# Sixteen token halves of the neighbourhood-attention output projection, worked inside latent attention

## The chip, the cores and the metric

The kernel runs on one core of one Trainium2 chip. TensorE (PE in the rows, with its weight loads as PEld), VectorE (DVE), ScalarE (ACT), GpSimd (POOL) and SyncE (SP) each work through a queue of their own in order and wait for one another on semaphores. The metric is device microseconds from one launch, the median of several runs.

## The reference, cut to what matters

The model is two layers of a diffusion step. Layer 0 mixes tokens with two attentions side by side, whose outputs are concatenated and projected once:

```python
def _even_mixer_latent(h, k_ctx, v_ctx, ckv_ctx, kr_ctx, w_in, q_norm, kv_norm, w_uq, w_ukv, rpb, w_out):
    ...
    oa = _neighbourhood_attention(qa, ka, va, k_ctx, v_ctx, rpb)
    ...
    ob = _blocked_attention(qb, kb, vb, (MLA_NOPE_DIM + MLA_ROPE_DIM) ** -0.5)
    return jnp.concatenate([oa.reshape(B, L, NA_WIDTH), ob.reshape(B, L, MLA_OUT)], axis=-1) @ w_out
...
        xs = xs + ms[:, :, 5] * ys
```

There are 640 tokens: 128 of the context stream, which attend to themselves alone, and 512 latent ones. Both attentions have 8 heads; `oa` and `ob` are 512 wide, `w_out` is 1024 by 1024. Since the projection is linear, the kernel projects `oa` and `ob` apart and adds both to `x`, scaled by the gate `mod[:, 5]`.

## The kernel before, in words

The kernel holds activations feature-major: 128 features on the partitions, 640 tokens along the free side, in KD = 8 tiles of features. A float32 product is made of three products in the fast 32-bit form: weights and activations are split into a high and a low part (`w2[:, slot, 0 or 1]`, `g2[:, k, 0 or 1]`, `h2[:, k, 0 or 1]`), and high-high, high-low and low-high are summed in PSUM. Weights come as a stream of numbered blocks of 128 by 1024 through a ring of RING = 4 raw buffers and 4 split slots: SP loads a block, ACT copies its high part (`split`, L909), DVE subtracts for the low part (`split`, L1536), TensorE uses it and raises `wt_free`. A split for block n waits until TensorE is done with block n - 4.

PSUM has eight banks of 512 columns; `pair(i)` is two of them as one tile of 640 columns, a half (HT = 320 tokens) in each.

Layer 0's mixer, in the order of TensorE:

1. Neighbourhood attention, `attend_pairs` (L2812). Its output lies in `g2`.
2. `out_proj` (L2875, called at L2942): the projection of `oa`, blocks 18 to 21 of the mixer, eight feature tiles m of 4 x 3 x 2 = 24 products of 320 columns, through all four pairs of banks. DVE adds each tile to `x` with `add_by_rows` (L1674), which also turns the latent tokens from column order into row order; tile m is written into the place that tile m - 1 was read from, so the tiles go in order.
3. The values of latent attention (`tok_tiles` at L2950, block 22), then queries and keys of four head pairs p (L2953, blocks 23 to 26). ACT copies the keys of head h into `kb[h]` (L1357, raising `mk_ev`); head 7's come out of bank pair 3, banks 6 and 7.
4. `latent_attention` (L2832): 32 units, l = 0 to 31, a unit being one head and one block of 128 latent queries against 640 keys; p, i = divmod(l, 8) gives the head pair and the place in it. In step l TensorE makes the scores of unit l + 2 (`score_mm`, plain float32, two passes), at i = 0, 3, 4 and 6 the values of two earlier units (`pair_values`), and transposes the weights of unit l (`weight_mm`, five tiles into banks 4 and 5). Scores alternate between two bank pairs, so those of l + 2 wait for the exponential of l (`s_exp`). DVE's step l is the maximum of the scores of l + 1 (`scores`), then reciprocal and scaling of unit l (`normalise`); ACT's step l is the exponential of unit l (`exp_unit`), then the copy of the transposed weights of unit l - 1 (`pt_evac`), and at i = 1 the copy of the finished head pair (`o_lat`). The context stream has steps of its own at i = 2, 5 and 7 (`ctx_score_mm`, `ctx_weight_mm`, `ctx_value_mm`) in bank 7.
5. `last_out_proj` (L2910): the projection of `ob`, blocks 27 to 30, out of `g2` again, then the norm and the next feed-forward layer.

Of the kernel before, what the change touches and what calls it, by code (L numbers as in the profile page):

```python
# [71 lines left out]
EM_PAIR = [0, 1, 3, 2, 0] + [(e - 4) % 3 for e in range(5, 14)]  # L72
V_BANK = [2, 3, 4, 5, 7]
# [177 lines left out]
def build(nc, a):  # L251
# [3 lines left out]
    with ctx:  # L255
# [140 lines left out]
        va = place("va", 6 * NLAT, at=h_at + (3 * 2 * T + 4 * (PAST + T)) * 4).rearrange("p (t c) -> p t c", t=6)  # L396
        pt_ctx = place("pt_ctx", 2 * P, at=h_at + (3 * 2 * T + 4 * (PAST + T) + 6 * NLAT) * 4)
# [94 lines left out]
        cx_mm, cx_neg, cx_exp, cx_p = sem("cx_mm"), sem("cx_neg"), sem("cx_exp"), sem("cx_p")  # L492
        cx_t, cx_ev, cx_pv, cx_low = sem("cx_t"), sem("cx_ev"), sem("cx_pv"), sem("cx_low")
# [140 lines left out]
        def pt_cols(g):  # L634

            return slice(g % 4 * P, (g % 4 + 1) * P)

# [270 lines left out]
        def _(act):  # L908
# [349 lines left out]
            def pt_evac(g, na):  # L1258
                h, b = UNITS[g]
                act.wait_ge(t_mm, g + 1)  # L1260
                if g >= 4:
                    act.wait_ge(pv_mm, NU if NU <= g < NU + 4 else g - 3)
                n = 1 if b == 0 else 3 if na else 5
                act.activation(pt[:, 0:n, pt_cols(g)],
                               turned(g)[:, 0:n * P].rearrange("p (k q) -> p k q", k=n), ACT.Copy).then_inc(t_ev, 1)

            def ctx_exp(p):
                act.wait_ge(cx_neg, p + 1)
                if p:
                    act.wait_ge(cx_t, p)  # L1270
                for v in range(2):
                    c = 4 + 2 * (p % 2) + v
                    ins = act.activation(sb3[:, v * P:(v + 1) * P], ps[:, 7, (1 + v) * P:(2 + v) * P], ACT.Exp,
# [3 lines left out]
            def ctx_evac(p):  # L1277
                act.wait_ge(cx_t, p + 1)
                if p:
                    act.wait_ge(cx_pv, p)  # L1280
                act.activation(pt_ctx, ps[:, 7, P:3 * P], ACT.Copy).then_inc(cx_ev, 1)

            def o_lat(p, cols=slice(0, NLAT), src=ps[:, 6, :]):
                act.activation(lat_of(g2[:, p, 0, :])[:, cols], src[:, cols], ACT.Copy).then_inc(o_hi, 1)
# [41 lines left out]
            for m in range(4):  # L1326
                split(n0 + 18 + m + LEAD, (n0 + 18 + m + LEAD) % RING)
# [7 lines left out]
            split(n0 + 22 + LEAD, (n0 + 22 + LEAD) % RING)  # L1335
            for t in range(6):
                if t < 5:
                    act.wait_ge(vb_mm, t + 1)
                else:
                    act.wait_ge(wt_free, done(n0 + 22))  # L1340
                act.activation(va[:, t, :], ps[:, 2 + t, :], ACT.Copy).then_inc(vb_ev, 1)

            for p in range(4):
                n = n0 + 23 + p
                split(n + LEAD, (n + LEAD) % RING)
# [7 lines left out]
                for hh in range(2):  # L1353
                    if p == 3 and hh:
# [4 lines left out]
                                   ).then_inc(mk_ev, 1)  # L1359
            for l in range(2, NL):  # L1360
# [4 lines left out]
                if i == 3:  # L1365
                    ctx_exp(p)
                if i == 6:
                    ctx_evac(p)
                if i == 0:
                    if p == 1:  # L1370
                        act.wait_ge(wt_free, done(n0 + 21))
                    act.wait_ge(cx_pv, p)
                    o_ctx(p - 1)
                if i == 1:
                    act.wait_ge(pv_mm, NU + l - 1)
                    o_lat(p - 1)
            act.wait_ge(cx_pv, 4)
            o_ctx(3)
            act.wait_ge(pv_mm, NU + NL - 2)
            o_lat(3, slice(0, 3 * P))  # L1380
            pt_evac(NU + NL - 1, False)
            act.wait_ge(pv_mm, NU + NL)
            o_lat(3, slice(3 * P, NLAT), last_out)
            for j in range(4):
                n = n0 + 27 + j
                if j < 3:
                    split(n + LEAD, (n + LEAD) % RING)
# [139 lines left out]
        def _(dve):  # L1527
# [451 lines left out]
            def last_projection(nn, n0, out_at, g, xb, l, s):  # L1979

                norm_scale(l, s)
                for j in range(4):
                    n = out_at + j
                    if j < 3:
                        split(n + LEAD)
# [147 lines left out]
            def ctx_scores(p):  # L2133
                dve.wait_ge(cx_mm, p + 1)
                dve.tensor_reduce(negmax[:, cx_cols(p)], ps[:, 7, P:3 * P].rearrange("p (v k) -> p v k", v=2), AX.X,
                                  ALU.max, negate=True).then_inc(cx_neg, 1)

            def ctx_normalise(p):
# [3 lines left out]
                both = sb3[:, 0:2 * P].rearrange("p (v k) -> p v k", v=2)  # L2142
# [3 lines left out]
            def o_lat(p, cols=slice(0, NLAT), src=ps[:, 6, :]):  # L2146
                return dve.tensor_tensor(lat_of(g2[:, p, 1, :])[:, cols], src[:, cols],
                                         lat_of(g2[:, p, 0, :])[:, cols].bitcast(fp32), ALU.subtract)

            def o_ctx(p):  # L2150
                return dve.tensor_tensor(ctx_of(g2[:, p, 1, :]), ps[:, 7, 0:P],
                                         ctx_of(g2[:, p, 0, :]).bitcast(fp32), ALU.subtract)

# [36 lines left out]
            for j in range(4):  # L2190
# [4 lines left out]
            split(n0 + 22 + LEAD)  # L2195
# [8 lines left out]
            for p in range(4):  # L2204
                split(n0 + 23 + p + LEAD)
# [13 lines left out]
            for l in range(NL):  # L2219
                p, i = divmod(l, 8)  # L2220
                if 1 < l + 1 < NL:
                    scores(NU + l + 1, False)
                normalise(NU + l)
                if i == 2:
                    ctx_scores(p)
                if i == 4:
                    ctx_normalise(p)
                if i == 0 and p:
                    dve.wait_ge(o_hi, 8 + 2 * p - 1)
                    o_ctx(p - 1).then_inc(cx_low, 1)  # L2230
                if i == 1 and p:
                    dve.wait_ge(o_hi, 8 + 2 * p)
                    o_lat(p - 1).then_inc(o_lo, 1)
            dve.wait_ge(o_hi, 15)
            o_ctx(3)
            dve.wait_ge(o_hi, 16)
            o_lat(3, slice(0, 3 * P))
            dve.wait_ge(o_hi, 17)
            o_lat(3, slice(3 * P, NLAT), last_out).then_inc(o_lo, 1)
# [146 lines left out]
        def _(pe):  # L2386
# [366 lines left out]
            def weight_mm(g, na):  # L2753

                h, b = UNITS[g]
                pe.wait_ge(s_p, g + 1)
# [584 lines left out]
```

## Time and profile before

| | |
|---|---|
| median of 3 runs | 2887.59 us (2887.43 to 2888.29) |
| profiled execution, first to last instruction | 2885.2 us, 2.4 us under that median |
| TensorE matmuls busy | 2841.8 us, 98% |
| TensorE weight loads busy | 2658.3 us, 92% |
| DVE, ACT, POOL busy | 73%, 41%, 12% |

The profiled execution shows its span; what lies around the span is the 2.4 us. A row of the timeline reads: start in us, duration in us, engine, line, operation, out <- in, shapes, count; in brackets the idle time before it and what ended it. Matmuls overlap, so a matmul's duration is longer than the distance to the next one's start, and that distance is what TensorE spends on it.

### The profile page before, as it was taken

What the parts mean: (1) busy time and instruction counts of PE and PEld (TensorE: products, weight loads), DVE (VectorE), ACT (ScalarE), POOL (GpSimd) and SP (SyncE); (2) the same over time, 40 slices, a digit from 0 to 9 for tenths busy, and PEclk for the clock granted to TensorE, in tenths of its full rate; (3) what the DMA queues carried; (4) which work ended last, traced back from release to release, by engine and by line L of the source; (5) the groups of instructions that cost most, each with busy time, mean ns of one, the idle gap of its engine ahead of it and who ended that gap; (6) DMA issues with size and microseconds to landing.
All of it is one profiled execution on the core that took longest, in us unless ns stands there. A gap on an engine that the chain in (4) does not pass through costs nothing. (4 is left out here: it accounts for less than half of the span.)

```text
span 2885.2 us, 46747 instructions
## 1 busy us (share of the span) xinstructions
PE 2841.8 (98%) x18154; PEld 2658.3 (92%) x18154; DVE 2112.8 (73%) x4053; ACT 1190.9 (41%) x2212; POOL 347.7 (12%) x436
## 2 busy tenths in 40 slices
PE   8999999999999999999999999999999999999998
PEld 5999999978789999999999998798887988999998
DVE  5898987766768989778878775755747467866856
ACT  5433535254666334356334354223233144533433
POOL 1000003120031000021000022202112033000001
PEclk9999999999999999999999999999999999999999
DMA  7544343521014433424433222324223231422221
GB/s 258 147 150 132 107 127 119 180 74 47 23 46 131 152 119 105 130 79 116 130 100 103 92 96 94 111 94 125 68 87 116 81 132 37 105 78 88 76 86 66
DMA packets 94238, 303.52 MB, mean 105 GB/s; under 512 B 10753, under 2 KB 21281, under 8 KB 93121
## 3 DMA queue, kind: packets, MB, share of 16 engines
q1 hardware_dynamic: 67328, 223.03, 23.8%
q0 software_dynamic: 21296, 63.58, 8.0%
q10 hardware_dynamic: 5392, 13.92, 1.3%
q8 instruction: 144, 2.36, 0.3%
q14 instruction: 78, 0.63, 0.1%
HBM read 285.14 MB, written 7.49 MB: 101 GB/s over the span
## 5 line engine op out<-in xcount | busy, mean ns | idle before, releaser
L2566 PE MATMUL ps<-g,w 128*128 128x320 f32 x4224 | 624.8, 308 | 0.0
L2566 PEld LDWEIGHTS ps<-g,w 128*128 128x128 f32 x4224 | 620.6, 187 | 0.8
L2533 PE MATMUL ps<-h,w 128*128 128x320 f32 x3744 | 578.3, 309 | 8.4 <-ACT swu L1022 4.6
L2533 PEld LDWEIGHTS ps<-h,w 128*128 128x128 f32 x3744 | 556.0, 188 | 10.3 <-ACT swu L1022 5.7
L2533 PE MATMUL ps<-e,w 128*128 128x320 f32 x2808 | 437.3, 309 | 0.1
L2533 PEld LDWEIGHTS ps<-e,w 128*128 128x128 f32 x2808 | 418.2, 188 | 0.4 <-DMA e<-tsum 0.4
L1541 DVE TENSOR_TENSOR w<-raw,w 128x1024 fp32r<-128x1024 f32 (+1 forms) x243 | 277.5, 1146 | 160.9 <-ACT w L915 144.7
L2714 PE MATMUL ps<-w,h 128*128 128x512 f32 x1596 | 367.4, 391 | 0.1
L2714 PEld LDWEIGHTS ps<-w,h 128*128 128x128 f32 x1596 | 298.1, 188 | 62.7 <-ACT rg L1486 1.0
L928 ACT ACTIVATE w<-w2s 128x512 fp32r<-128x512 f32 x312 | 194.1, 631 | 275.2 <-DVE w2s L1693 84.2
L915 ACT ACTIVATE w<-raw 128x1024 fp32r<-128x1024 f32 x123 | 128.9, 1061 | 264.2 <-PE ps L2400 130.9
L1720 DVE TENSOR_TENSOR w<-w2s,w 128x512 fp32r<-128x512 f32 x312 | 209.6, 684 | 3.6 <-ACT w L928 2.4
L2400 PE MATMUL ps<-h,w 128*128 128x320 f32 (+1 forms) x1344 | 204.2, 312 | 0.0
L2400 PEld LDWEIGHTS ps<-h,w 128*128 128x128 f32 x1344 | 199.0, 188 | 1.7 <-issue 1.4
L1670 DVE SCALAR_TENSOR_TENSOR x<-ps,gate,x 128x128 f32<-128x128 f32 x216 | 108.3, 545 | 125.7 <-PE ps L2566 113.2
L922 ACT ACTIVATE w<-raw 128x768 fp32r<-128x768 f32 (+1 forms) x120 | 106.0, 886 | 220.9 <-PE ps L2566 189.0
L933 ACT ACTIVATE w<-raw 128x512 fp32r<-128x512 f32 x234 | 145.0, 624 | 70.4 <-PE ps L2566 70.1
L781 POOL DMA_DIRECT2D cond<-in_ada x80 | 43.0, 538 | 920.8 <-DVE acol L1556 914.9
L733 POOL TENSOR_TENSOR tmp_q<-tmp_q 128x320 f32<-128x320 f32 (+1 forms) x72 | 79.1, 1099 | 594.9 <-ACT tmp_q L962 585.9
L2400 PE MATMUL ps<-g,w 128*128 128x320 f32 x888 | 131.4, 309 | 0.0
L2400 PEld LDWEIGHTS ps<-g,w 128*128 128x128 f32 x888 | 130.4, 188 | 0.3 <-issue 0.3
L1556 DVE CUSTOM_DVE_ANT_0 unused<-cond,crow 128x512 f32<-128x512 f32 x160 | 110.1, 688 | 9.8 <-DMA cond<-in_ada 5.3
(305 smaller groups left out, 3672.4 us busy)
## 6 DMA issues: line engine op xcount, KB each, us to landing
raw<-in_ws SPq DMA_DIRECT2D x303, 512.0 KB, 3.7
cond<-in_ada POOLq DMA_DIRECT2D x80, 512.0 KB, 3.9
raw<-in_ws SPq DMA_DIRECT2D x96, 384.0 KB, 3.1
raw<-in_ada SPq DMA_DIRECT2D x32, 512.0 KB, 3.6
cond_em<-in_ada POOLq DMA_DIRECT2D x16, 512.0 KB, 3.9
e<-tsum POOLq DMA_DIRECT2D x12, 640.0 KB, 6.3
ada<-in_ada SPq DMA_DIRECT2D x5, 1024.0 KB, 17.9
rst<-in_state ACTq DMA_DIRECT2D x4, 1024.0 KB, 4.8
```

What stands on the lines that cost most here:

```text
L915: act.activation(w2[:, slot_of(n), 0, :], raw_of("w", n), ACT.Copy).then_inc(wt_hi, 1)
L922: act.activation(w2[:, slot_of(n), 0, 0:cols], raw_of("w", n)[:, 0:cols], ACT.Copy).then_inc(wt_hi, 1)
L928: act.activation(left(q, f, m, 0), left_value(q, f, m), ACT.Copy).then_inc(left_hi, 1)
L933: act.activation(left(q, f, m, 0), quarter(b, half), ACT.Copy).then_inc(left_hi if m == 0 else wt_hi, 1)
L1541: dve.tensor_tensor(w2[:, slot, 1, 0:cols], raw_of("w", n)[:, 0:cols], w2[:, slot, 0, 0:cols].bitcast(fp32), ALU.subtract).then_inc(wt_lo, 1)
L1556: dve.tensor_tensor_reduce(at if row else spare, at, rows[:, row, c0:c1], 1.0, 0.0, ALU.mult, ALU.add, acol[:, k, to:to + 1]).then_inc(ada ...
L1670: ins = dve.scalar_tensor_tensor(part(xn[:, m, :]), part(pair(pr)), g[:, m, st:st + 1], part(xn[:, m, :]), ALU.mult, ALU.add)
L1720: dve.tensor_tensor(lo, left_value(q, f, m) if m else quarter(n, 0), hi, ALU.subtract).then_inc(left_lo, 1)
L2400: mm = pe.matmul(pair_half(pr, half, width), w2[:, slot, wi, at:at + cols], rhs(k, ri)[:, half * width:(half + 1) * width], start=(k == 0 ...
L2533: mm = pe.matmul(ps[:, 4 * s + bank, 0:HT], w2[:, at // 2, wi, c:c + P], rhs(k, ri), start=start and k + wi + ri == 0, stop=(k == 3 and wi ...
L2566: mm = pe.matmul(pair_half(pr, half), w2[:, slot_of(n), wi, c:c + P], half_of(g2[:, k, ri, :], half), start=k + wi + ri == 0, stop=(k == n ...
L2714: mm = pe.matmul(ps[:, bank_of(t), :], ones_tile(src(k, ri), t), w2[:, slot_of(n), wi, kk * 512:(kk + 1) * 512], start=(k == 0 and ri == 0 ...
```

## The change

The four weight blocks of the first projection move behind those of latent attention (they are now blocks 23 to 26, the value and query-key blocks 18 to 22). `out_proj` is called with no block. Its 192 products are issued inside `latent_attention` by `na_out_steps(l)`: tile m is made in two token halves of 320, one half after the other, all in bank 7. A half is 4 x 3 products; a slot is three of them. Step l = 1 has 4 slots, each later step 2, so a half ends in every odd step (MLA_SLOTS, MLA_AT). DVE adds half d with `add_na_half`, in its next step, between the maximum and `normalise`; TensorE's next half waits for that. The context stream gives up bank 7 and uses columns 128 to 383 of bank 5, beside the transposed weights: its products stand ahead of a unit's transposes at i = 0, 4 and 5 (`mla_ctx_step`), and ACT copies them at the head of `pt_evac` (`mla_ctx_out`): a copy `sbc` of the scores at i = 0, weights at i = 4, output at i = 5. The output of latent attention now lies in `m2`, the first four tiles of `h2`, since `g2` is still being read. Three splits move into latent attention, behind step l = 9, 17 and 25 on ACT and a step later on DVE.

```diff
+NA_OUT_FIRST = 0
+MLA_SLOTS = [0, 4] + [2] * 30
+MLA_HALVES = 2 * (KD - 2 * NA_OUT_FIRST)
+MLA_SPLITS = {9: 27, 17: 28, 25: 29}
...
+        m2 = h2[:, 0:4]
+        sbc = place("sbc", 2 * P, at=h_at + 4 * 2 * T * 4)
+        mctx = place("mctx", P, at=h_at + (4 * 2 * T + 2 * P) * 4)
...
+        mla_ctx = ps[:, 5, P:3 * P]
...
             def pt_evac(g, na):
...
+                if not na:
+                    mla_ctx_out(*divmod(g - NU, 8))
                 act.activation(pt[:, 0:n, pt_cols(g)],
                                turned(g)[:, 0:n * P].rearrange("p (k q) -> p k q", k=n), ACT.Copy).then_inc(t_ev, 1)
 
+            def mla_ctx_out(p, i):
+
+                if i == 0:
+                    act.activation(sbc, mla_ctx, ACT.Copy).then_inc(cx_raw, 1)
+                if i == 4:
+                    act.activation(pt_ctx, mla_ctx, ACT.Copy)
+                if i == 5:
+                    if p:
+                        act.wait_ge(cx_low, p)
+                    act.activation(ctx_of(m2[:, p, 0, :]), mla_ctx[:, 0:P], ACT.Copy)
+                    act.activation(mctx, mla_ctx[:, 0:P], ACT.Copy).then_inc(o_hi, 1)
...
                 if i == 1:
                     act.wait_ge(pv_mm, NU + l - 1)
-                    o_lat(p - 1)
+                    o_lat(p - 1, to=m2)
+                if l in MLA_SPLITS:
+                    split(n0 + MLA_SPLITS[l])
...
+            def add_na_half(d):
+
+                m, h = divmod(d + 4 * NA_OUT_FIRST, 2)
+                g = mod[:, 5, m, :]
+                if h and m % 2:
+                    dve.wait_ge(wt_free, done(na_out_block(m // 2)))
+                else:
+                    dve.wait_ge(na_half, d - d // 4 + 1)
+                if h == 0:
+                    dve.wait_ge(x_upd, EM_X + m)
+                    dve.scalar_tensor_tensor(ctx_of(x[:, m, :]), ps[:, 7, 0:NCTX], g[:, 0:1], ctx_of(x_cols[:, m, :]),
+                                             ALU.mult, ALU.add)
+                at, c0, c1 = (NCTX, 0, (HT - NCTX) // ROWS) if h == 0 else (0, (HT - NCTX) // ROWS, GRID_W)
+                dve.scalar_tensor_tensor(by_rows(lat_of(x[:, m, :]))[:, :, c0:c1], by_columns(ps[:, 7, at:HT]), g[:, 1:2],
+                                         by_columns(lat_of(x_cols[:, m, :]))[:, :, c0:c1], ALU.mult, ALU.add
+                                         ).then_inc(x_upd if h else na_add, 1)
...
                 if 1 < l + 1 < NL:
                     scores(NU + l + 1, False)
+                if l - 1 in MLA_AT:
+                    add_na_half(MLA_AT[l - 1])
                 normalise(NU + l)
...
+                if l == 1:
+                    split(V_UP + RING + 4)
...
             def weight_mm(g, na):
...
                 elif not na:
                     pe.wait_ge(t_ev, g - 1 if g >= NU + NL - 2 else g)
+                    mla_ctx_step(*divmod(g - NU, 8))
+                pe.wait_ge(s_p, g + 1)
...
+            def na_out_steps(l):
+
+                for i in range(sum(MLA_SLOTS[:l]), sum(MLA_SLOTS[:l + 1])):
+                    d, k = divmod(i, 4)
+                    m, h = divmod(d + 4 * NA_OUT_FIRST, 2)
+                    n = na_out_block(m // 2)
+                    if d == 0 and k == 0:
+                        pe.wait_ge(mk_ev, MLH)
+                    if k == 0 and h == 0 and m % 2 == 0:
+                        have(n)
+                    if k == 0 and h:
+                        pe.wait_ge(na_add, d // 2 + 1)
+                    elif k == 0 and d:
+                        pe.wait_ge(x_upd, EM_X + m)
+                    at = m % 2 * 4 * P + k * P
+                    for wi, ri in ((0, 0), (0, 1), (1, 0)):
+                        mm = pe.matmul(ps[:, 7, 0:HT], w2[:, slot_of(n), wi, at:at + P], half_of(g2[:, k, ri, :], h),
+                                       start=(k == 0 and wi == 0 and ri == 0), stop=(k == 3 and wi == 1))
+                    if k == 3:
+                        mm.then_inc(wt_free if h and m % 2 else na_half, 1)
...
+                    na_out_steps(l)
                     if l != NL - 2:
                         weight_mm(g, False)
...
-            out_proj(n0 + 18, EM_X, 4, 0)
+            out_proj(n0 + 18, EM_X, 4, 0, blocks=NA_OUT_FIRST)
...
-            last_out_proj(n0 + 27, EM_X + 8, 4, 2)
+            last_out_proj(n0 + 27, EM_X + 8, 4, 2, rhs=of_m)
```

TensorE at the start of latent attention, before: scores of units 2 and 3 (`kb` by `qb`, 512 and 128 keys), transposes of units 0 and 1 (`ident` by `sb`), scores of unit 4 and the context scores of head pair 0.

```order
L2400 MATMUL ps<-h_50,w_55 128x384 x12
L2729 MATMUL ps<-kb_127,qb 128x512
L2730 MATMUL ps<-kb_127,qb 128x128
L2764 MATMUL ps<-ident,sb_120 128x128 x5
L2729 MATMUL ps<-kb_127,qb 128x512
L2730 MATMUL ps<-kb_127,qb 128x128
L2764 MATMUL ps<-ident,sb_124 128x128 x5
L2729 MATMUL ps<-kb_127,qb 128x512
L2730 MATMUL ps<-kb_127,qb 128x128
L2772 MATMUL ps<-kb_127,qb 128x128 x2
L2764 MATMUL ps<-ident,sb_120 128x128 x5
```

The same place after the change.

```order
L2442 MATMUL ps<-h_50,w_55 128x384 x12
L2771 MATMUL ps<-kb_127,qb 128x512
L2772 MATMUL ps<-kb_127,qb 128x128
L2815 MATMUL ps<-kb_127,qb 128x128 x2
L2807 MATMUL ps<-ident,sb_120 128x128 x5
L2771 MATMUL ps<-kb_127,qb 128x512
L2772 MATMUL ps<-kb_127,qb 128x128
L2840 MATMUL ps<-g_89,w_55 128x320 x12
L2807 MATMUL ps<-ident,sb_124 128x128 x5
L2771 MATMUL ps<-kb_127,qb 128x512
L2772 MATMUL ps<-kb_127,qb 128x128
L2840 MATMUL ps<-g_89,w_55 128x320 x6
```

The context scores moved ahead of the first transposes, and the first half of the projection (`g` by `w`, 12 products) stands between the scores of unit 3 and the transposes of unit 1.

ACT at the same place, before: keys of head 6 into `kb`, transposed weights of unit 0 into `pt`, exponential of unit 2 into `sb`, keys of head 7, transposed weights of unit 1.

```order
L1357 ACTIVATE kb_128<-ps 64x768
L1264 ACTIVATE pt<-ps 128x5x128
L1255 ACTIVATE sb_120,rsum<-ps,negmax 128x640
L1357 ACTIVATE kb_128<-ps 64x768
L1264 ACTIVATE pt<-ps 128x5x128
```

And after.

```order
L1378 ACTIVATE kb_128<-ps 64x768
L1288 ACTIVATE sbc<-ps 128x256
L1282 ACTIVATE pt<-ps 128x5x128
L1271 ACTIVATE sb_120,rsum<-ps,negmax 128x640
L1378 ACTIVATE kb_128<-ps 64x768
L931 ACTIVATE w_55<-raw 128x1024
L1282 ACTIVATE pt<-ps 128x5x128
```

The copy of the context scores came ahead of `pt`, and a split (`w` from `raw`) behind the keys of head 7.

ACT at l = 8 to 10, the turn to the second head pair, before: exponential of unit 9, transposed weights of unit 8, output of head pair 0 into `g`, exponential of unit 10.

```order
L1255 ACTIVATE sb_120,rsum<-ps,negmax 128x640
L1264 ACTIVATE pt<-ps 128x5x128
L1284 ACTIVATE g_89<-ps 128x512
L1255 ACTIVATE sb_124,rsum<-ps,negmax 128x640
```

And after; the output goes into `h`.

```order
L1271 ACTIVATE sb_120,rsum<-ps,negmax 128x640
L1288 ACTIVATE sbc<-ps 128x256
L1282 ACTIVATE pt<-ps 128x5x128
L1306 ACTIVATE h_50<-ps 128x512
L931 ACTIVATE w_55<-raw 128x1024
L1271 ACTIVATE sb_124,rsum<-ps,negmax 128x640
```

Between the transposes of unit 8 and the exponential of unit 10 there now stand two more activations.

## Rows read from the trace of the kernel before

**Rows 1.** The page, part 1: busy time, share of span, instructions.
```profile
PE 2841.8 (98%) x18154; PEld 2658.3 (92%) x18154; DVE 2112.8 (73%) x4053; ACT 1190.9 (41%) x2212; POOL 347.7 (12%) x436
```
**Rows 2.** Busy time by stretch: length, PE, PEld, DVE, ACT, POOL, clock, DMA, GB/s.
```profile
672.54:700.81 28.27, 28.27 (x194) 28.27 (x193) 14.58 (x18) 5.78 (x7) 0.00 (x0) 1.00 0.26 73
700.81:733.73 32.92, 32.92 (x201) 31.52 (x200) 26.46 (x48) 16.28 (x22) 0.00 (x0) 1.00 0.23 70
733.73:822.57 88.84, 85.47 (x680) 62.68 (x678) 58.84 (x125) 56.93 (x129) 0.56 (x1) 1.00 0.05 19
```
**Rows 3.** TensorE's waits from 672.5 to 822.6 us: total, times, longest.
```profile
PE ps L2764 <- DVE sb L2130: 1.3, 2, 0.8
PE ps L2729 <- ACT sb L1255: 1.3, 3, 0.4
PE ps L2807 <- ACT pt L1264: 0.8, 1, 0.8
```
**Rows 4.** Timeline, TensorE, units 9 to 12.
```profile
763.41 1.02 PE L2729 MATMUL ps<-kb,qb 96*128 96x512 f32 x2
...
764.49 0.71 PE L2764 MATMUL ps<-ident,sb 128*128 128x128 f32 x5
765.63 1.12 PE L2729 MATMUL ps<-kb,qb 96*128 96x512 f32 x2 [0.43 <-ACT sb L1255]
...
766.82 0.61 PE L2772 MATMUL ps<-kb,qb 96*128 96x128 f32 x4
...
768.99 1.31 PE L2807 MATMUL ps<-pt,va 128*64 128x128 f32 x20
770.23 0.76 PE L2764 MATMUL ps<-ident,sb 128*128 128x128 f32 x5
```
**Rows 5.** Timeline, ACT, in the same stretch.
```profile
763.61 0.70 ACT L1264 ACTIVATE pt<-ps 128x640 f32<-128x640 f32 x1 [1.37 <-PE ps L2764]
764.21 0.59 ACT L1284 ACTIVATE g<-ps 128x512 fp32r<-128x512 f32 x1
764.69 0.80 ACT L1255 ACTIVATE sb<-ps,negmax 128x640 f32<-128x640 f32 x1
765.37 0.21 ACT L1255 ACTIVATION_READ_ACCUMULATOR sb<-ps,negmax 128x1 f32 x1
```
**Rows 6.** Timeline, ACT: a copy of 256 columns and what follows it; two splits.
```profile
817.45 0.38 ACT L1281 ACTIVATE pt_ctx<-ps 128x256 f32<-128x256 f32 x1
817.71 0.80 ACT L1255 ACTIVATE sb<-ps,negmax 128x640 f32<-128x640 f32 x1
...
822.89 2.00 ACT L915 ACTIVATE w<-raw 128x1024 fp32r<-128x1024 f32 x2
```
**Rows 7.** Timeline, TensorE and ACT, start of latent attention.
```profile
742.59 0.74 PE L2764 MATMUL ps<-ident,sb 128*128 128x128 f32 x5 [0.49 <-DVE sb L2130]
...
743.16 1.02 PE L2729 MATMUL ps<-kb,qb 96*128 96x512 f32 x2
...
744.24 0.71 PE L2764 MATMUL ps<-ident,sb 128*128 128x128 f32 x5
...
744.87 0.81 ACT L1357 ACTIVATE kb<-ps 64x768 f32<-64x768 f32 x1
```
**Rows 8.** DVE's groups from 672.5 to 850 us, shapes apart.
```profile
L2122 DVE TENSOR_REDUCE negmax<-ps 128x1 f32<-128x640 f32 x32 | 26.3, 820 | 15.3 <-PE ps L2730 15.2
...
L1541 DVE TENSOR_TENSOR w<-raw,w 128x1024 fp32r<-128x1024 f32 x13 | 16.8, 1292 | 6.7 <-ACT w L915 6.7
L1679 DVE SCALAR_TENSOR_TENSOR x<-ps,mod,x 128x512 f32<-128x512 f32 x8 | 9.8, 1228 | 0.0
...
L1677 DVE SCALAR_TENSOR_TENSOR x<-ps,mod,x 128x128 f32<-128x128 f32 x8 | 2.8, 351 | 13.1 <-PE ps L2400 12.9
```
**Rows 9.** Timeline, TensorE: second projection, from the last values on.
```profile
822.57 10.83 PE L2400 MATMUL ps<-g,w 128*128 128x320 f32 x72
833.24 14.24 PE L2506 MATMUL ps<-g,w 128*128 128x320 f32 x96
```

More of the change, by code:

```diff
@@ L72 @@
 EM_PAIR = [0, 1, 3, 2, 0] + [(e - 4) % 3 for e in range(5, 14)]
+NA_OUT_FIRST = 0
+MLA_SLOTS = [0, 4] + [2] * 30
+MLA_HALVES = 2 * (KD - 2 * NA_OUT_FIRST)
+MLA_AT = {next(l for l in range(len(MLA_SLOTS)) if sum(MLA_SLOTS[:l + 1]) >= 4 * (d + 1)): d for d in range(MLA_HALVES)}
+MLA_SPLITS = {9: 27, 17: 28, 25: 29}
 V_BANK = [2, 3, 4, 5, 7]
@@ L636, in pt_cols, with na_out_block @@
             return slice(g % 4 * P, (g % 4 + 1) * P)
+        mla_ctx = ps[:, 5, P:3 * P]
+        def na_out_block(j):
+            return EM_AT + (18 if j < NA_OUT_FIRST else 23) + j
+        V_UP = EM_AT + 18 + NA_OUT_FIRST
         def cx_cols(p):
@@ L1325, in _ @@
             o_ctx(3)
-            for m in range(4):
-                split(n0 + 18 + m + LEAD, (n0 + 18 + m + LEAD) % RING)
+            for m in range(2 + NA_OUT_FIRST):
+                split(n0 + 18 + m + LEAD)
             act.wait_ge(em_ld4, 32)
@@ L2189, in _ @@
             dve.wait_ge(ada_ev, 6)
-            for j in range(4):
+            for j in range(NA_OUT_FIRST):
                 split(n0 + 18 + j + LEAD)
@@ L2194, in _ @@
                     add_by_rows(m, (m + 1) % 4, mod[:, 5], EM_X + m + 1)
-            split(n0 + 22 + LEAD)
+            for j in range(2):
+                split(n0 + 18 + NA_OUT_FIRST + j + LEAD)
             dve.wait_ge(em_ld4, 32)
@@ L2783, in ctx_value_mm @@
-            def ctx_value_mm(p):
-                pe.wait_ge(cx_ev, p + 1)
-                for v in range(2):
-                    mm = pe.matmul(ps[64 * v:64 * v + 64, 7, 0:P], va[:, 5, (2 * p + v) * 64:(2 * p + v) * 64 + 64],
-                                   pt_ctx[:, v * P:(v + 1) * P], start=True, stop=True)
-                mm.then_inc(cx_pv, 1)
+                    part = mla_ctx[:, v * P:(v + 1) * P]
+                    if i == 0:
+                        pe.matmul(part, ctx_of(qb[0:NOPE + ROPE, 2 * p + v, :]),
+                                  ctx_of(kb[2 * p + v][0:NOPE + ROPE, PAST:]), start=True, stop=True)
@@ new lines, in mla_ctx_step @@
+                    if i == 4:
+                        pe.wait_ge(cx_p, p + 1)
+                        pe.transpose(part, sbc[:, v * P:(v + 1) * P], ident)
+                    if i == 5:
+                        pe.matmul(mla_ctx[64 * v:64 * v + 64, 0:P], va[:, 5, (2 * p + v) * 64:(2 * p + v) * 64 + 64],
+                                  pt_ctx[:, v * P:(v + 1) * P], start=True, stop=True)
+            def na_out_steps(l):
[17 more added lines that the diff above has]
+                        mm.then_inc(wt_free if h and m % 2 else na_half, 1)
@@ L2873, in _, with out_proj @@
             attend_pairs()
-            def out_proj(n, xb, lag, lo, pairs=None, before_last_pair=None):
-                for j in range(4):
+            def out_proj(n, xb, lag, lo, pairs=None, before_last_pair=None, blocks=4):
+                for j in range(blocks):
                     have(n + j)
@@ L3193, in stream_blocks, with na_output @@
     wo = w["mix_w_out"][0]
-    output(wo[:na])
+    na_out = tiles(wo[:na])
+    def na_output(j0, j1):
+        for j in range(j0, j1):
+            put(na_out[:, :, 2 * j * P:(2 * j + 1) * P], na_out[:, :, (2 * j + 1) * P:(2 * j + 2) * P])
+    na_output(0, NA_OUT_FIRST)
     ukv = w["mla_w_ukv"][0].reshape(KVR, MLH, NOPE + VD)
```

137 lines of the change are left out of this document (59 added, 78 removed).

## The prediction

> **What bounds the kernel now.** I read the page first, then the busy time by stretch, then TensorE's waits in the stretch that the change touches, then the timelines. TensorE is busy for 98% of the span [rows 1]. A busy share can hide waits, so the reader is to look at the distances between starts. In the first projection 192 products take 28.27 us [rows 2], 0.147 each, and nothing waits. In latent attention the five transposes of unit 0 start at 742.59, the scores of unit 3 at 743.16 and the next transposes at 744.24 [rows 7]: 0.57 for five transposes, 1.08 for a unit's scores. The values of two units take 1.24, from 768.99 to 770.23 [rows 4]. These distances stand again wherever no wait does. So TensorE is the bound in latent attention too, and DVE (58.84 of 88.84 us) and ACT (56.93) are not [rows 2]. The stretch has only six waits, 3.4 us by the rows: three ended by ACT's exponential, two by DVE's scaling (one at the start, one at the end), one by ACT's copy at the end [rows 3]. A wait costs more than its row: the transposes at 764.49 are through at 765.06, but the scores start at 765.63 and their first pair takes 1.12 instead of 1.02 [rows 4], so the wait of 0.43 costs 0.67. With 0.2 to 0.25 more for each of six, **the waits of before cost 4.7 us**: 0.7 at the start, three times 0.67 at the turn of a head pair, 2.0 at the end.
>
> **The change, part by part.** The 192 products lose their stretch of 28.27 us, and the same 192 return between TensorE's other work, 0.147 each: 28.2 us. As TensorE has next to no free time there, this is an exchange and not a gain; what can change is the waits and the price of the seams. The sum is made against the profiled execution, 2885.2 us, and moved to the median, 2.4 above it.
>
> *Between the attentions.* TensorE now goes from the last values of neighbourhood attention straight to the values of latent attention. ACT's and DVE's work there loses the cover of 28 us: two splits, the DMA issues of the cached keys, DVE's copies into `kb`. In the stretch that follows DVE was busy 26.46 of 32.92 us and ACT 16.28 [rows 2], with part of that the fifth split and the last two tiles' additions, which now go. Each has some 10 us, the values' time and the first query tile's, until TensorE asks for something. Nothing, then; without the cover the two added splits of DVE would cost 2.6 us [rows 8]. SP's entries stand in the same order and POOL waits for the last scores as before: nothing.
>
> *Start of latent attention.* The context scores (0.61 with their overlap [rows 4], about 0.44 to the next start) now fill most of the wait at 742.59: 0.25 is left of 0.7. But the first half uses bank 7, where head 7's keys lie until ACT has copied them. ACT did that from 744.87 to 745.68 [rows 7]; the copy of the context scores ahead of it moves it by 0.26, the distance from such a copy to the next activation [rows 6], so to 745.94. TensorE is at the half when the scores of unit 3 end, at 744.24: it waits 1.75, with the restart 1.85. Before, it made the transposes of unit 1 in that time. Behind ACT's copy of the keys stands a split (1.0 us [rows 6]), behind that DVE's part of it (1.2), and behind that, in DVE's queue, the maximum of unit 3 (0.8 [rows 8]) and the first half's addition (0.9, below): 745.94 + 3.9 = 749.8. TensorE wants bank 7 again at 746.05 + 1.76 + 0.57 + 1.08 = 749.5; with the signal and the restart it waits 0.6. **Start: 2.7, where 0.7 was.**
>
> *Turns of a head pair*, l = 9, 17 and 25. From the end of the transposes of unit 8, A = 763.41, ACT before needed 0.20 to start, 0.60 for the copy, 0.48 for the output, 0.89 for the exponential with its sum, and TensorE started 0.05 later: A + 2.22 [rows 5]. It had asked at A + 1.08 + 0.57 = A + 1.65. Now it asks later by a slot pair of six products, 0.88: at A + 2.53. ACT gets 0.26 for `sbc` and 0.96 for the split, the distance of two splits [rows 6]: A + 3.44. The wait is 0.9, with the restart 1.0. Queued behind the split are the exponential of unit 10 and through it the scores of unit 12. **Three times 1.0, where 0.67 was.**
>
> *End.* Unit 30's transposes wait for DVE's scaling and the last values for ACT's copy [rows 3]. Half 14's addition now precedes that scaling, six more products precede TensorE's question; the two are about equal. **2.0 as before.**
>
> *Seams.* After values, whose tiles are 64 wide, 72 products take 10.83 us, and 96 elsewhere 14.24, by which 72 would take 10.72 [rows 9]: the first costs 0.11 more. Transposes in that place cost 0.05 more, 0.76 against 0.71 [rows 4]. Fifteen times values are now followed by products instead of transposes: 15 x 0.055 = **0.8**.
>
> *DVE's additions.* The trace has none of 192 or 320 turned columns. The nearest row is the turned 512 at 1.23 us, against 0.35 for 128 plain [rows 8]; between them lie about 0.56 and 0.83, so a first half takes 0.9 with its context part and a second one 0.83. From below, plain columns, 0.4 and 0.55; from above the whole 1.23. I take the middle. Between two halves TensorE does transposes and scores (1.65) or values as well (2.9), so the addition lies beside them but for the start. All else (second output buffer, fewer splits at the end) lies beside the second projection, where TensorE does not wait.
>
> **Sum**: new 2.7 + 3.0 + 2.0 + 0.8 = 8.5, less 4.7, is +3.8, in the span 2889.0; as time **2891.4 us**.
>
> Bounds: keys at least 1.4 and at most 2.1; the split at the turns between nothing and 1.3 each; the additions nothing to 1.0 at each of four places; the seams nothing to 0.11 at each of 31 steps, 3.4. The low ends give -1, the high ends +11.
>
> **Rivals.** *The waits at the turns fill up.* The products are work to do in every wait; if ACT and DVE keep up from unit 1 on, there remain the start's 0.25 and the keys' 1.85, the end's 2.0 and the seams' 0.8: 4.9 - 4.7 = +0.2, 2887.8 us. For it speaks that both engines are a third idle; against it the order of ACT's queue, where the split stands ahead of the exponential.
>
> *TensorE has hidden room*, the rival on the faster side. Its weight loads are busy 62.68 of 88.84 us in latent attention, where in the first projection they fill all 28.27 [rows 2]. If the 26 us between were free, the products would go into them: 2887.6 - 26 = 2861 us; it decides from 6 us of such room on. Against it: a float32 score holds the array for two passes of 0.43 on one pair of loads, so loads are rare and the starts are still as dense as the passes allow [rows 4]. The Trainium skill, "Perfetto Trace Analysis", Identifying the Most-Contended Engine, says that matmul busy is a poor measure for TensorE and weight-load busy the better one, by which this rival would be the forecast; the starts in this trace do not bear it out.
>
> *One bank for sixteen halves*, slower. Every half must be added before the next starts. My margin at i = 2 is 0.4 us (addition at A + 4.2, products at A + 4.6), elsewhere over 1.5. If DVE is later than that by its reductions and splits, each exposed half costs up to 1.0: at four places +4, 2895; at all sixteen +16, 2907. The Trainium skill, "Perfetto Trace Analysis", Matmuls, wants independent groups to rotate through different banks so that one's evacuation overlaps the next's products, which speaks against this change. No row of before can show it: its first projection went through all four pairs.
>
> That the change does not do what it says is excluded by the order: the products stand where it puts them.
>
> **How the numbers follow.** My forecast, +1.5 to +5.8 us: 0.50. The turns fill up, -5.8 to +1.5: 0.22. Hidden room, below -5.8: 0.04. One bank, or waits of that kind, beyond +5.8: 0.24. A measurement of this kernel tells 0.2%, 5.8 us, from no change. So faster 0.04, same 0.72, slower 0.24. The range takes in the filled turns and half of the slower case: 2885.5 to 2897.
>
> **What the profile after would show.** TensorE without a stretch of 192 products, and 12 or 6 between scores and transposes. A wait of about 1.75 us before the first half, ended by ACT's keys; three of 0.7 to 0.9 before scores, ended by ACT's exponential, with a split just ahead of it; two at the end as before; none before the values. Latent attention about 121 us, 88.84 + 28.2 + 3.8. Wrong would make it: waits on DVE's additions in every head pair, a seam price at each of the 31 steps, ACT or DVE late between the attentions, or a granted clock under 1.00 in latent attention, which it was throughout before [rows 2].

## The result and the profile after

The changed kernel takes 2891.08 us (median of 20 runs, 2889.66 to 2894.79), the kernel before 2887.55 (20 runs): ratio 1.0013, 95% interval 1.0007 to 1.0019. That is 3.5 us slower: less than the 0.2% that the prediction named as what a measurement can tell, though the interval excludes no change, and 0.3 us under the forecast. The profiled execution lasts 2889.9 us, 4.7 more than the one before: 3.3 of it lie in the stretches below, and 1.1 ahead of them, where the clock fell at 184 us (last section).

The page's first part, and the busy time by stretch (columns as in [rows 2]; the stretches are the values, queries and keys, then latent attention):

```profile
PE 2846.2 (98%) x18154; PEld 2662.0 (92%) x18154; DVE 2113.2 (73%) x4061; ACT 1191.9 (41%) x2220; POOL 347.4 (12%) x436
```

```profile
673.63:706.68 33.05, 33.05 (x200) 31.61 (x199) 25.66 (x47) 18.85 (x26) 0.00 (x0) 1.00 0.27 84
706.68:826.92 120.24, 114.79 (x872) 91.18 (x870) 74.70 (x152) 62.34 (x141) 0.56 (x1) 1.00 0.09 32
```

The stretch of 28.27 us is gone and latent attention has grown from 88.84 to 120.24: it took back 28.27 and 3.1 more. The stretch between the attentions is 33.05 where it was 32.92, so taking the cover away cost next to nothing there. TensorE's waits from 672.5 to 832 us (total, times, longest), against [rows 3]:

```profile
PE ps L2771 <- ACT sb L1271: 2.3, 3, 0.8
PE ps L2840 <- ACT kb L1378: 1.6, 1, 1.6
PE ps L2861 <- ACT pt L1282: 0.8, 1, 0.8
PE ps L2807 <- DVE sb L2145: 0.6, 1, 0.6
```

The start on the timeline, against [rows 7]: the first transposes hardly wait any longer, since the context scores run until they are ready. TensorE then stands before the first half until head 7's keys are copied; the split and VectorE's part of it come behind.

```profile
714.88 0.61 PE L2815 MATMUL ps<-kb,qb 96*128 96x128 f32 x4
715.34 0.77 PE L2807 MATMUL ps<-ident,sb 128*128 128x128 f32 x5
715.95 1.02 PE L2771 MATMUL ps<-kb,qb 96*128 96x512 f32 x2
717.92 0.81 ACT L1378 ACTIVATE kb<-ps 64x768 f32<-64x768 f32 x1
718.63 1.05 ACT L931 ACTIVATE w<-raw 128x1024 fp32r<-128x1024 f32 x1
718.78 2.03 PE L2840 MATMUL ps<-g,w 128*128 128x320 f32 x12 [1.59 <-ACT kb L1378]
719.71 1.23 DVE L1556 TENSOR_TENSOR w<-raw,w 128x1024 fp32r<-128x1024 f32 x1 [2.70 <-ACT w L931]
721.19 1.02 PE L2771 MATMUL ps<-kb,qb 96*128 96x512 f32 x2
721.85 0.55 DVE L2187 SCALAR_TENSOR_TENSOR x<-ps,mod,x 128x192 f32<-128x192 f32 x1
722.45 1.15 PE L2840 MATMUL ps<-g,w 128*128 128x320 f32 x6
```

A turn, against [rows 4, 5]. The transposes of unit 8 end at A = 746.10, where the next scores start:

```profile
746.10 1.02 PE L2771 MATMUL ps<-kb,qb 96*128 96x512 f32 x2
746.30 0.38 ACT L1288 ACTIVATE sbc<-ps 128x256 f32<-128x256 f32 x1 [2.92 <-PE ps L2807]
746.58 0.70 ACT L1282 ACTIVATE pt<-ps 128x640 f32<-128x640 f32 x1
747.10 1.13 PE L2840 MATMUL ps<-g,w 128*128 128x320 f32 x6
747.16 0.61 ACT L1306 ACTIVATE h<-ps 128x512 fp32r<-128x512 f32 x1
747.64 1.07 ACT L931 ACTIVATE w<-raw 128x1024 fp32r<-128x1024 f32 x1
747.81 0.69 DVE L2162 TENSOR_TENSOR h<-ps,h 128x512 fp32r<-128x512 f32 x1 [0.67 <-ACT h L1306]
748.07 0.71 PE L2807 MATMUL ps<-ident,sb 128*128 128x128 f32 x5
748.42 0.81 DVE L2137 TENSOR_REDUCE negmax<-ps 128x1 f32<-128x640 f32 x1
748.59 0.81 ACT L1271 ACTIVATE sb<-ps,negmax 128x640 f32<-128x640 f32 x1
749.41 0.55 DVE L2187 SCALAR_TENSOR_TENSOR x<-ps,mod,x 128x192 f32<-128x192 f32 x1
749.54 1.12 PE L2771 MATMUL ps<-kb,qb 96*128 96x512 f32 x2 [0.76 <-ACT sb L1271]
750.64 1.13 PE L2840 MATMUL ps<-g,w 128*128 128x320 f32 x6
```

ScalarE's five activations follow one another without a gap, the split fourth and the exponential last; the scores that wait for it start at 749.54, A + 3.44, as forecast.

### The profile page after: what moved, and what is told of

It is laid out like the page before. It is cut to its first block and busy times, and to the rows that moved or that the text cites. A ratio compares the mean times of both kernels' runs of the same rounds, so it can differ in the third digit from the quotient of the medians.

```text
span 2889.9 us, 46752 instructions
## 1 busy us (share of the span) xinstructions
PE 2846.2 (98%) x18154; PEld 2662.0 (92%) x18154; DVE 2113.2 (73%) x4061; ACT 1191.9 (41%) x2220; POOL 347.4 (12%) x436
## 5 line engine op out<-in xcount | busy, mean ns | idle before, releaser
L2608 PE MATMUL ps<-g,w 128*128 128x320 f32 x4224 | 624.9, 309 | 0.0
L2608 PEld LDWEIGHTS ps<-g,w 128*128 128x128 f32 x4224 | 620.6, 188 | 0.8
L2575 PEld LDWEIGHTS ps<-h,w 128*128 128x128 f32 x3744 | 557.6, 188 | 8.7 <-ACT swu L1038 5.2
L2442 PE MATMUL ps<-h,w 128*128 128x320 f32 (+1 forms) x1416 | 215.0, 312 | 0.0
L2442 PEld LDWEIGHTS ps<-h,w 128*128 128x128 f32 x1416 | 209.6, 188 | 1.8 <-issue 1.6
L1730 DVE TENSOR_TENSOR w<-raw,w 128x512 fp32r<-128x512 f32 x156 | 106.4, 684 | 0.0
L1571 DVE CUSTOM_DVE_ANT_0 cond<-cond,crow 128x1024 f32<-128x1024 f32 x80 | 98.0, 1225 | 2.8
```

The lines of the kernel that those rows point to most:

```text
L1571: dve.tensor_tensor_reduce(at if row else spare, at, rows[:, row, c0:c1], 1.0, 0.0, ALU.mult, ALU.add, acol[:, k, to:to + 1]).then_inc(ada ...
L1730: dve.tensor_tensor(lo, quarter(n + m - 5, 1), hi, ALU.subtract).then_inc(wt_lo, 1)
L2442: mm = pe.matmul(pair_half(pr, half, width), w2[:, slot, wi, at:at + cols], rhs(k, ri)[:, half * width:(half + 1) * width], start=(k == 0 ...
L2575: mm = pe.matmul(ps[:, 4 * s + bank, 0:HT], w2[:, at // 2, wi, c:c + P], rhs(k, ri), start=start and k + wi + ri == 0, stop=(k == 3 and wi ...
L2608: mm = pe.matmul(pair_half(pr, half), w2[:, slot_of(n), wi, c:c + P], half_of(g2[:, k, ri, :], half), start=k + wi + ri == 0, stop=(k == n ...
```

## The experiments

A run's time scatters by 2 us and more, and the kernel before, run again beside the experiments, had medians of 2887.1 to 2887.6. So each run is also judged by its latent attention, from the first scores to the second projection, in its profile. That is one execution each; the granted clock was 1.00 throughout this stretch but in the three profiles named below (both of the early keys, and that of the additions made twice).

| kernel | latent attention, us | time, us |
|---|---|---|
| changed kernel | 120.24 | 2891.08 |
| splits two steps later | 118.38 | 2889.32 |
| splits and VectorE's low part later | 117.39 | 2888.26 |
| keys of head 7 early | 121.90, again 121.87 | 2891.07, again 2889.81 (one run) |
| keys early and split of block 26 later | 118.26 | 2886.94 |
| all four moves | 115.43 | 2885.09 |
| other slots | 117.06 | 2887.77 |
| all four moves, products made twice | 143.24 | 2913.18 |
| additions made twice | 123.65 | 2893.95 |
| context stream alone | 93.65 (before: 88.84) | 2891.95 |
| four moves and the end | 114.56 | 2883.31 |
| four moves, the end and other slots | 113.66 | 2884.22 |

**Splits later.**

```diff
-MLA_SPLITS = {9: 27, 17: 28, 25: 29}
+MLA_SPLITS = {11: 27, 19: 28, 27: 29}
```

> The three splits inside latent attention move from the turn of a head pair to two steps later (behind step 11, 19 and 27 on ScalarE, a step later on VectorE). Theory (the split ahead of the exponential makes the wait of 1.0 us at each turn): the exponential is then done 2.48 us after the transposes of the turn's first unit, TensorE asks for it at 2.54, so these waits go; but the addition of the half that ended at the turn is done at 3.86 and TensorE, early by 1.0 us, asks for bank 7 at 3.62, so about 0.4 comes back as a wait on VectorE's addition. 3 x 0.6 = 1.8 us less than the changed kernel, 2889.3. Rival A (the split alone sets the turn, nothing is late next): 3.0 less, 2888.1. Rival B (the wait at the turn comes from elsewhere, as the copy of the context scores): no change, 2891.1.

Measured: 2889.32 us, latent attention 1.86 less. The waits before scores are gone from the list, which begins at 660 us here: two of the three waits on `sb` lie ahead of 672 us, in neighbourhood attention, and one of 0.6 at the end as in the changed kernel. No row takes the place of those that went, but from the scores at the turn to the products behind them it is now 1.39 us (748.31 to 749.70), where elsewhere it is 1.00:

```profile
PE ps L2840 <- ACT kb L1378: 1.6, 1, 1.6
PE ps L2807 <- DVE sb L2145: 1.2, 3, 0.6
PE ps L2861 <- ACT pt L1282: 0.8, 1, 0.8
```

```profile
748.31 1.11 PE L2771 MATMUL ps<-kb,qb 96*128 96x512 f32 x2
...
749.70 1.15 PE L2840 MATMUL ps<-g,w 128*128 128x320 f32 x6
```

At each turn 0.62 us is won, and 0.39 stays, as the theory said; that it is the wait for the addition, the next run shows.

**And the low part later** (the edit above, and on VectorE):

```diff
-                if i == 1 and p:
+                if i == 2 and p:
                     dve.wait_ge(o_hi, 8 + 2 * p)
                     o_lat(p - 1, to=m2).then_inc(o_lo, 1)
```

> As the run before, and VectorE's low part of the finished head pair moves behind the scaling of the next unit, so that the addition is no longer behind it. Theory: addition done 2.95 us after the transposes of the turn's first unit, asked for at 3.62: no wait at the three turns, 3.0 us less than the changed kernel, 2888.1. Rival A (the split alone): the same as the run before. Rival B: no change, 2891.1.

Measured: 2888.26 us, latent attention 2.85 less, 0.95 for each turn. With the run before, this tells the split (0.62 at a turn) from the addition that came late behind VectorE's low part (0.33).

**Keys early.**

```diff
                 for hh in range(2):
-                    if p == 3 and hh:
-                        pt_evac(NU, False)
-                        exp_unit(NU + 2, False)
                     act.activation(kb[2 * p + hh][0:NOPE, :],
...
                                    ).then_inc(mk_ev, 1)
+                    if p == 3 and hh:
+                        pt_evac(NU, False)
+                        exp_unit(NU + 2, False)
```

> ScalarE copies head 7's keys straight behind head 6's, ahead of the context scores' copy, the weights of unit 0 and the exponential of unit 2. Theory: the wait of 1.86 us before the first half goes to nothing, but the split behind it on ScalarE ends when it did, VectorE's part of it and the first half's addition too, and TensorE asks for bank 7 1.86 us earlier: a wait of about 2.0 us before the second half, ended by VectorE's addition, takes its place. Time within 0.3 us of the changed kernel, 2891.1. Rival (the copy of the keys is what the start waits for): 1.9 less, 2889.2.

Measured: 2891.07 us. The wait moved as the theory said, from ScalarE's keys to VectorE's addition (timeline, TensorE):

```profile
722.13 1.31 PE L2840 MATMUL ps<-g,w 128*128 128x320 f32 x6 [1.79 <-DVE x L2187]
```

But latent attention grew by 1.66, which the theory did not have. The stretches behind that wait (columns as in [rows 2]; the clock is the third number from the end) show why: TensorE's granted clock fell to 0.50, 1.2 GHz, the lower of its two levels. The six products behind the wait, the transposes and the scores took 1.67 us longer together than in the changed kernel.

```profile
720.34:722.13 1.79, 0.00 (x0) 0.00 (x1) 1.79 (x5) 1.16 (x5) 0.00 (x0) 1.00 0.12 37
722.13:723.00 0.87, 0.87 (x6) 0.87 (x7) 0.83 (x3) 0.14 (x2) 0.00 (x0) 0.97 0.77 259
723.00:726.00 3.00, 3.00 (x9) 1.93 (x9) 1.59 (x5) 1.46 (x3) 0.00 (x0) 0.50 0.19 78
```

The same kernel was profiled once more:

> The run with head 7's keys copied early once more. In its profile TensorE's granted clock fell to half for 3.2 us behind the wait that took the place of the old one, and latent attention was 121.90. Theory (the fall belongs to one execution): 120.3 with a clock of 1.00 behind the wait, or 121.9 with the fall; nothing between.

```profile
721.50:724.00 2.50, 2.50 (x10) 2.01 (x9) 1.71 (x5) 0.55 (x1) 0.00 (x0) 0.50 0.26 107
```

121.87 and the same fall, in a run of 2889.81 us. Why the median of the first eleven runs still equals the changed kernel's is not settled: in the one profile of the changed kernel, half-clock stretches at 184 and 2410 us took about 1.5 each, and neither profile of this kernel has them.

**Keys early and the split of block 26 later** (ScalarE and VectorE no longer split block 26 at the start; 3: 26 joins the table).

```diff
-MLA_SPLITS = {9: 27, 17: 28, 25: 29}
+MLA_SPLITS = {3: 26, 9: 27, 17: 28, 25: 29}
...
```

> As the run before, and the split of block 26, which is not needed before the thirteenth half, moves from the start to behind step 3 (ScalarE) and 4 (VectorE). Theory: both waits at the start go, 1.86 and 0.25: 2.1 us less than the changed kernel, 2889.0. Rival (the keys alone): 1.9 less here and in the run before. Rival (a new wait on the late exponential of unit 2 or 3 takes its place): no change, 2891.1.

Measured: latent attention 1.99 less, as the theory said, where the keys' move alone gave nothing; the split's move alone was not run. The time, 2886.94 us, is 4.1 less, 2.1 more than the stretch explains; the interval of its ratio to before (0.9993 to 1.0011) is wide enough for that.

**All four moves.**

> All four moves together: head 7's keys copied early, the split of block 26 behind step 3, the three splits two steps behind the turns, VectorE's low part behind the scaling. Theory (the waits at the start and at the turns are apart from each other): latent attention, 120.24 us in the changed kernel's profile, gets shorter by 1.99 and 2.85, what the runs before took off it: 115.4, where before both stretches together had 117.1. Time 2891.1 - 4.8 = 2886.3, a little under the kernel before. Rival (another wait takes their place, as each move makes some engine late elsewhere): not under 117.4, what the splits and the low part alone gave.

Measured: 115.43 and 2885.09 us, ratio to before 0.9993 (0.9984 to 1.0002). The four moves together take off 4.81, and 1.99 and 2.85 make 4.84: start and turns are independent. By this interval the kernel is not told from the one before.

**Other slots.**

```diff
-MLA_SLOTS = [0, 4] + [2] * 30
+MLA_SLOTS = [4 if l % 8 in (1, 2, 5, 7) else 0 for l in range(32)]
```

> Only the slots change: four in each step whose place in the head pair is 1, 2, 5 or 7, none in the others, so that products never follow values and twelve of them stand in the turn's first step instead of six. Theory: at the turns TensorE asks for the exponential at 3.41 us instead of 2.54, and it is done at 3.44: 0.9 less three times; no seam behind values: 0.8 less. Latent attention 120.24 - 3.5 = 116.7, time 2887.6. Rival A (no price at the seams): 117.5. Rival B (two halves in steps that follow each other make one bank the bound, as the addition must lie between them): 0.5 or more at each of seven places, 120 or more.

Measured: 117.06, 2887.77 us; 3.2 less of the 3.5 expected. At the turns 0.06 of wait and 0.1 of restart are left, so these gave 2.6 and the seams 0.55. No half waits for the bank, though two now follow each other.

**Products twice**, on top of the four moves:

```diff
+                        for r in range(2):
                             mm = pe.matmul(ps[:, 7, 0:HT], w2[:, slot_of(n), wi, at:at + P], half_of(g2[:, k, ri, :], h),
...
```

> As the run with all four moves, and each of the 192 products is made twice, so that this part of the projection counts double in the output. Theory (the products have no free time to go into): 192 x 0.147 = 28.2 us more, latent attention 143.6, time 2914.5. Rival (TensorE has hidden room while its weight loads are idle): half of it or less, under 130.

Measured: 27.8 us more, 0.145 for each product, though before there was a fifth of latent attention without a weight load:

```profile
705.66:821.09 115.43, 113.89 (x873) 91.16 (x871) 75.43 (x152) 62.73 (x141) 0.56 (x1) 1.00 0.10 33
```

```profile
708.88:852.12 143.24, 141.69 (x1065) 119.18 (x1063) 75.44 (x152) 62.73 (x141) 0.56 (x1) 1.00 0.08 27
```

The idle weight loads (115.43 - 91.16 = 24.3 us before, 24.1 after) are not room; they stay as they are.

**Additions twice**, each behind the first:

```diff
...
+                link(dve.scalar_tensor_tensor(by_rows(lat_of(x[:, m, :]))[:, :, c0:c1], by_columns(ps[:, 7, at:HT]), g[:, 1:2],
+                                              by_columns(lat_of(x_cols[:, m, :]))[:, :, c0:c1], ALU.mult, ALU.add))
                 dve.scalar_tensor_tensor(by_rows(lat_of(x[:, m, :]))[:, :, c0:c1], by_columns(ps[:, 7, at:HT]), g[:, 1:2],
```

> The changed kernel with each addition of a half made twice on VectorE, the second behind the first (the same values are written again): about 0.95 us more for each of sixteen. Theory (bank 7 is free 0.7 us ahead of TensorE at the turns, 2.0 or more elsewhere, and just in time at the start): 1.0 more at the start, 0.4 at each turn, 0.9 at the end where the addition stands ahead of the scaling of unit 30, nothing elsewhere: latent attention 123.4, time 2894.2. Rival (one bank for sixteen halves: every addition is in TensorE's way): 0.95 at each of fifteen, 134 and 2905.

Measured: 3.4 us more in latent attention. From scores to products at a turn went from 1.10 to 1.44 us, 1.0 in all, and the wait at the end from 0.61 to 1.57; the others hide the second addition. At the start the first half took 1.1 us longer and the transposes behind it 0.5, because the clock fell there, and that hid the addition's delay. The parts sum up to what was expected, but the start's by another cause, so there the agreement is chance:

```profile
720.15 3.17 PE L2844 MATMUL ps<-g,w 128*128 128x320 f32 x12 [1.59 <-ACT kb L1378]
...
825.18 0.73 PE L2811 MATMUL ps<-ident,sb 128*128 128x128 f32 x5 [1.57 <-DVE sb L2145]
```

```profile
720.50:723.00 2.50, 2.50 (x12) 2.50 (x11) 1.92 (x2) 0.55 (x1) 0.00 (x0) 0.53 0.00 0
```

**Context stream alone.**

```diff
-NA_OUT_FIRST = 0
-MLA_SLOTS = [0, 4] + [2] * 30
+NA_OUT_FIRST = 4
+MLA_SLOTS = [0] * 32
...
-MLA_SPLITS = {9: 27, 17: 28, 25: 29}
+MLA_SPLITS = {11: 30}
...
```

> One part of the change alone: the context stream in bank 5, while the 192 products stay in a stretch of their own between the attentions, as in the kernel before (and the split of block 30 stands behind step 11). Theory: the context scores fill the wait at the first transposes, 0.5 less; at the turns the copy of the context scores puts the exponential 0.26 later, 2.48 us after the transposes of the turn's first unit, with no products ahead of TensorE's question at 1.65: a wait of 1.05 instead of 0.67, 1.15 more for three. Latent attention 88.85 + 0.65 = 89.5, time 2887.6 + 0.7 = 2888.3. Rival (the context stream's new order is the whole loss): 92, time 2891.

Measured: 93.65 and 2891.95 us. The forecast of 89.5 fell, and the loss is even over the rival's 92. Of the 4.8 us, 2.0 are lost up to the first turn's scores, 1.2 from each turn to the next and 0.4 behind the last. The timeline of TensorE and ScalarE at the start and at the turns:

```profile
746.98 0.39 ACT L1301 ACTIVATE sbc<-sbc,negmax 128x128 f32<-128x128 f32 x1
747.37 0.39 ACT L1301 ACTIVATE sbc<-sbc,negmax 128x128 f32<-128x128 f32 x1
747.75 0.78 ACT L1271 ACTIVATE sb<-ps,negmax 128x640 f32<-128x640 f32 x1
...
748.68 1.12 PE L2769 MATMUL ps<-kb,qb 96*128 96x512 f32 x2 [0.77 <-ACT sb L1271]
...
768.22 1.12 PE L2769 MATMUL ps<-kb,qb 96*128 96x512 f32 x2 [0.49 <-ACT sb L1271]
...
769.65 0.74 PE L2805 MATMUL ps<-ident,sb 128*128 128x128 f32 x5
770.34 1.13 PE L2769 MATMUL ps<-kb,qb 96*128 96x512 f32 x2
...
789.88 1.13 PE L2769 MATMUL ps<-kb,qb 96*128 96x512 f32 x2 [0.49 <-ACT sb L1271]
```

The wait at a turn grew little, 0.49 for the 0.43 of [rows 4], but from turn to turn it is 21.66 us, where before had 20.48 (765.63 to 786.11). The 1.18 us between lie in delays that are mostly too short for the list of waits: at the turn shown, the transposes ahead of the waiting scores start 0.15 later than without a delay, those behind them (769.65) 0.24, and the scores at 770.34 0.14, with a first pair that takes 0.10 longer. The scores at 770.34 and at 748.68 wait behind the context's two exponentials, which now stand ahead of the exponential of the head pair's fourth unit, before ahead of the fifth's; the forecast had priced the copy `sbc` alone. What the exponentials and the copies cost apart, no run tells. The split of block 30 is not the cause: the next pair has none and takes 21.68. In the changed kernel the six products of each step cover this: its period of 28.17 us less 48 x 0.147 is 21.1, and 20.2 without the split and the low part (0.95 a turn), less than before.

**The four moves and the end.**

```diff
+                    if l == NL - 1:
+                        weight_mm(g, False)
                     na_out_steps(l)
-                    if l != NL - 2:
+                    if l < NL - 2:
                         weight_mm(g, False)
```

> As the run with all four moves, and in the last step the transposes stand ahead of the last half's second six products, so that these lie in the wait for ScalarE's copy ahead of the last values. Theory: that wait, 0.79 in its row and about 0.95 in distance, goes: latent attention 115.43 - 0.95 = 114.5, time 2884.2 on the same footing as that run. Rival (the transposes wait for VectorE's scaling of unit 31 instead): 115.4.

Measured: 114.56 and 2883.31 us, ratio to before 0.9985 (0.9977 to 0.9994). The last six products start at 817.40, behind the transposes, and the last values at 818.46 without a wait for ScalarE's copy. This is the first kernel that beats the one before by more than its interval. In the list from 660 us on one row is left; two of its waits lie ahead of 672 us, and one of 0.60 in latent attention, ahead of unit 30's transposes:

```profile
PE ps L2806 <- DVE sb L2146: 1.2, 3, 0.6
```

**And other slots.**

```diff
-MLA_SLOTS = [0, 4] + [2] * 30
+MLA_SLOTS = [4 if l % 8 in (1, 2, 5, 7) else 0 for l in range(30)] + [2, 2]
```

> As the run before, and four slots in each step whose place in the head pair is 1, 2, 5 or 7, none elsewhere, but two and two in the last two steps. Theory: fourteen seams behind values go, of which the slots' own run gave 0.55 beside its turns: latent attention 113.9, time 2883.6. Rival (two halves in steps that follow each other, with a split moved to where VectorE has an addition less far away, bring a wait back): 114.5 or more.

Measured: latent attention 113.66, 0.9 less than in the run before; time 2884.22 us (0.9980 to 0.9998), which the scatter does not tell from the run before.

## Why the prediction was right

- **An exchange, not a gain.** Right: 28.27 us out, 120.24 - 88.84 = 31.40 in, and products made twice cost 0.145 each. *Hidden room* falls with that. The Trainium skill, "Perfetto Trace Analysis", Identifying the Most-Contended Engine, judges room by the share of peak that is reached and by the weight loads' busy share; by the second, the 24 us without a load would be room, and for this stretch of two-pass float32 scores the measurement decides against it.
- **Start.** The wait for the keys was forecast at 1.85 with its restart: from 715.95 the scores take 1.00 and the half starts 1.83 later. Mis-sized were the two small terms: the first transposes lost 0.05 and not 0.25, the second half 0.26 and not 0.6 (722.45, where 721.19 + 1.00 was due). In all 2.2 for 2.7, and moving keys and split took 1.99 off.
- **Turns.** Forecast 1.0; the distance from transposes to scores is 1.48 where others have 0.54, and the scores take 0.10 longer: 1.04. The cause is shown too, with one thing that the prediction left out: without the split the addition is next, at 0.33 a turn. So *the turns fill up* was wrong: the split, and what comes late behind it, keeps them.
- **End.** 2.0 as forecast; the distances give 0.89 and 0.96.
- **Seams.** 0.8 forecast. What the other terms leave is 120.24 - (28.27 + 88.84 - 4.7) - 2.2 - 3.1 - 1.85 = 0.7, and the other slots won 0.55. Distances agree: behind values, six products and the transposes after them take 1.53 us where the transposes alone took 0.60, so 0.93 for six; behind scores six cost 0.88. Fifteen times 0.05 is 0.7.
- **One bank.** The Trainium skill, "Perfetto Trace Analysis", Matmuls, wants independent groups to rotate through banks. Not doing so costs next to nothing here: bank 7 is free 0.68 us before TensorE asks at the turns (the prediction had a margin of 0.4) and 1.97 or more at the other halves, and only the second half waits for it, 0.26. Doubling the additions showed it: only the turns and the end paid for them, with the start hidden. It is a margin that a faster TensorE uses up, as the run with the splits alone showed.
- **What it did not see**: that the context stream's new order costs 4.8 us by itself and is paid for by the products' cover. The sum was right because the terms that it names were those that the cover leaves over. The prediction had not worked that out, so in this it was lucky.
- **Delays under the list of waits.** The prediction read six waits before and forecast none before values after. Before had two more, ahead of the scores at 744.90 and 747.23, which start 0.11 and 0.13 late and take 0.10 longer: 0.45 us, so its waits cost 5.1 and not 4.7. After, the values at 736.42 start 0.12 late, behind ScalarE's two copies of the context's output, and so in the next two head pairs: 0.36. The two nearly cancel.

```profile
744.90 1.12 PE L2729 MATMUL ps<-kb,qb 96*128 96x512 f32 x2
...
747.23 1.13 PE L2729 MATMUL ps<-kb,qb 96*128 96x512 f32 x2
```

```profile
736.42 1.31 PE L2861 MATMUL ps<-pt,va 128*64 128x128 f32 x20
```

The terms' sum was +3.8; latent attention, less the 28.27 us that went, shows +3.1, and the medians +3.5. The mechanism of the terms that it names was right, but that the median came within 0.3 us of the forecast is partly luck, as a run scatters by more and the start was forecast 0.5 too high.

## What to carry to other kernels

Work moved into the gaps of another stage on the same busy engine is an exchange; its gain is only the waits that it fills, so look at which waits it can reach and put it there, as the last products before the last copy. Where a step is put into an engine's queue, ask who is behind it: three splits and VectorE's low part in a better place were worth 2.85 us. A single move in a chain of waits can show nothing, as the early copy of the keys did, when the next wait is as long; test pairs.

## What the runs showed of the hardware

In these runs TensorE's granted clock fell to half, 1.2 GHz, behind some waits of 1.6 to 2.5 us, and not behind others. Behind the wait of 1.59 us for the keys it stayed at 1.00 in the changed kernel, and fell to 0.53 in the run with the additions twice; behind the 1.79 us of the early keys it fell in both profiles. At 184 us, far from the change, it fell behind a wait of 2.52 in the changed kernel and not in the one before, and behind the same wait in nine of the fourteen profiles on record:

```profile
184.21 2.12 PE L2575 MATMUL ps<-h,w 128*128 128x320 f32 x8 [2.52 <-DVE swu L1836]
```

```profile
185.00:188.00 3.00, 3.00 (x13) 3.00 (x13) 3.00 (x7) 1.26 (x3) 0.00 (x0) 0.50 0.00 0
```

Before has 23 matmuls and a clock of 1.00 in that stretch. Such a fall lasted some 3 us at these places and cost 1.5 to 1.7, half of what the change itself costs, so a kernel's time can't be read closer than that from one execution. What decides whether it comes stays open.
